# Two items of each mixture kept on the chip, and another order of the sums at the end of the second mixture

## The diff under test

The last two items stay on the chip: ScalarE and VectorE move both into 64 late rows, whose place is now in `xT` (layer 0) or `tok` (layer 1), and the comparisons that make `late_pick` are twice as wide. GpSimd waits for one store fewer before the gathers. In layer 1 TensorE puts the tokens and the late rows of both tiles ahead of the gathered rows, and weights the first half of tile 1 too, so that VectorE's two adds on tile 1 are gone.

```diff
@@ constants and views
+LATE = 2 * SLOTS
-        late_eq, late_pick = view(1440, 6, SLOTS), view(1952, 3, SLOTS)
-        late_pickT = view(6656, 3 * P, rows=SLOTS)
-        y_late = view(0, D, rows=SLOTS)
+        late_eq, late_pick = view(1440, 6, LATE), view(1952, 3, LATE)
+        late_pickT = view(6656, 3 * P, rows=LATE)
+        def y_late(l):
+            return xT[:, :, :].rearrange("p c t -> p (c t)")[0:LATE, 0:D] if l == 0 else tok[0:LATE, 2, :]
@@ GpSimd, ahead of the gathers
-                pool.wait_ge(sem(f"y_stored{l}_0"), ((n + 1) >> 1) * 16)
-                pool.wait_ge(sem(f"y_stored{l}_1"), (n >> 1) * 16 + 16)
+                pool.wait_ge(sem(f"y_stored{l}_0"), (n >> 1) * 16)
+                pool.wait_ge(sem(f"y_stored{l}_1"), ((n + 1) >> 1) * 16)
@@ TensorE, combine
                 tokens(1, 0)
                 pe.wait_ge(sem("late_pick_moved"), l + 1)
                 pe.wait_ge(sem("items_over"), l + 1)
-                pe.wait_ge(sem("y_late_ready"), 4 * l + 4)
+                pe.wait_ge(sem("y_late_ready"), 8 * l + 8)
+                if l == 1:
+                    tokens(1, 1)
                 late_rows(0, 0, True).then_inc(sem("half_ready"), 1)
                 late_rows(0, 1, False)
                 pe.wait_ge(sem("weights_turned"), 6 if l == 0 else 10)
-                weighted_rows(0, 1).then_inc(sem("half_ready"), 1)
-                late_rows(1, 0, True).then_inc(sem("half_ready"), 1)
-                tokens(1, 1)
-                late_rows(1, 1, False)
-                weighted_rows(1, 1).then_inc(sem("half_ready"), 1)
+                if l == 0:
+                    weighted_rows(0, 1).then_inc(sem("half_ready"), 1)
+                    late_rows(1, 0, True).then_inc(sem("half_ready"), 1)
+                    tokens(1, 1)
+                    late_rows(1, 1, False)
+                    weighted_rows(1, 1).then_inc(sem("half_ready"), 1)
+                else:
+                    late_rows(1, 0, False)
+                    late_rows(1, 1, False)
+                    weighted_rows(0, 1).then_inc(sem("half_ready"), 1)
+                    weighted_rows(1, 0).then_inc(sem("half_ready"), 1)
+                    weighted_rows(1, 1).then_inc(sem("half_ready"), 1)
@@ ScalarE, end of mixture
-                m = n - 1
+                m = n - 2
...
-                act.wait_ge(sem(f"h_ready{l}"), n + 1)
...
-                for q in range(2):
-                    move(y_late[:, q * 256:(q + 1) * 256], ps[SLOTS * q:SLOTS * (q + 1), 1, 0:256]).then_inc(sem("y_late_ready"), 1)
+                for i in range(2):
+                    act.wait_ge(sem(f"h_ready{l}"), n + i)
+                    act.activation(hs[64:128, :], ps[0:64, 0, 0:256], ACT.Silu).then_inc(sem(f"silu_ready{l}"), 1)
+                    act.wait_ge(sem(f"xg_ready{l}"), n + i)
+                    move(xg, ps[:, 2, 0:256]).then_inc(sem(f"xg_moved{l}"), 1)
+                    act.wait_ge(sem(f"y_ready{l}"), n + i)
+                    for q in range(QUARTERS - 2 * i):
+                        move(y_late(l)[SLOTS * i:SLOTS * (i + 1), q * 256:(q + 1) * 256],
+                             ps[SLOTS * q:SLOTS * (q + 1), 1, 0:256]).then_inc(sem("y_late_ready"), 1)
@@ VectorE, routing: late_eq and late_pick over LATE slots instead of SLOTS
-                step(dve.tensor_scalar(begun, table[:, EXPERTS:EXPERTS + 1], -float(SLOTS), 2.0 * SLOTS, ALU.mult, ALU.add))
+                step(dve.tensor_scalar(begun, table[:, EXPERTS:EXPERTS + 1], -float(SLOTS), 3.0 * SLOTS, ALU.mult, ALU.add))
...
@@ VectorE, combine
-                    first = rows_of[l][j][:, 0, 0:512] if j < 2 else ps[0:rows_in(j), sum_bank(j, 0), :]
+                    first = rows_of[l][j][:, 0, 0:512] if j + l < 2 else ps[0:rows_in(j), sum_bank(j, 0), :]
...
                 add(0, 0)
                 add(0, 1)
                 stats(0)
-                add(1, 0)
                 if l == 0:
-                    add(1, 1)
+                    for c in range(2):
+                        add(1, c)
                 finish(0)
-                if l == 1:
-                    add(1, 1)
                 stats(1)
                 finish(1)
```

More of the change, by code:

```diff
@@ L94, in make_constants @@
     put("fold", np.tile(np.eye(ROWS), (P // ROWS, 1)))
-    put("slot", np.arange(SLOTS)[None])
+    put("slot", np.arange(LATE)[None])
     put("earlier", np.tril(np.ones((4, 4)), -1).reshape(1, 16))
@@ L454, in _ @@
                     + [hold("m_ready0", 4), hold("m_ready0", 8)])
-            sp.wait_ge(sem("y_late_ready"), 4)
+            sp.wait_ge(sem("y_late_ready"), 8)
             for n, (b, w) in enumerate(((KB, a["kv_w_k"]), (VB, a["kv_w_v"]), (QB, a["attn_w_q"][0]), (OB, a["attn_w_o"][0]))):
@@ L599, in late_rows @@
                     return pe.matmul(ps[0:rows, sum_bank(j, half), :], late_pickT[:, j * P:j * P + rows],
-                                     y_late[:, half * 512:(half + 1) * 512], start=False, stop=final)
+                                     y_late(l)[:, half * 512:(half + 1) * 512], start=False, stop=final)
                 def weighted_rows(j, half):
@@ L782, in turn_late_pick @@
                 for j in range(TILES[l]):
-                    last = pe.matmul(ps[0:SLOTS, LATE_BANK[l], j * P:(j + 1) * P], late_pick[:, j, :], ident, start=True, stop=True)
+                    last = pe.matmul(ps[0:LATE, LATE_BANK[l], j * P:(j + 1) * P], late_pick[:, j, :], ident, start=True, stop=True)
                 last.then_inc(sem("late_pick_turned"), 1)
@@ L1171, in move_late_pick @@
                     act.wait_ge(sem("late_pick_turned"), l + 1)
-                    move(late_pickT[:, 0:TILES[l] * P], ps[0:SLOTS, LATE_BANK[l], 0:TILES[l] * P]).then_inc(sem("late_pick_moved"), 1)
+                    move(late_pickT[:, 0:TILES[l] * P], ps[0:LATE, LATE_BANK[l], 0:TILES[l] * P]).then_inc(sem("late_pick_moved"), 1)
                 def diagonals():
@@ L1632, in post_and_route @@
                     eq = late_eq[:, c * n:(c + 1) * n, :]
-                    step(dve.tensor_tensor(eq, cst("slot").unsqueeze(1).broadcast_to([P, n, SLOTS]),
-                                           rk2[:, c, :].unsqueeze(2).broadcast_to([P, n, SLOTS]), ALU.is_equal))
-                    step(dve.tensor_tensor(eq, eq, last_dim(wts[:, c, 0:n], n, SLOTS), ALU.mult))
+                    step(dve.tensor_tensor(eq, cst("slot").unsqueeze(1).broadcast_to([P, n, LATE]),
+                                           rk2[:, c, :].unsqueeze(2).broadcast_to([P, n, LATE]), ALU.is_equal))
+                    step(dve.tensor_tensor(eq, eq, last_dim(wts[:, c, 0:n], n, LATE), ALU.mult))
                 dve.tensor_tensor(late_pick[:, 0:n, :], late_eq[:, 0:n, :], late_eq[:, n:2 * n, :], ALU.add).then_inc(sem("late_pick_ready"), 1)
@@ L1650, in pick_item @@
                 for c in range(2):
-                    ins = dve.tensor_tensor(eq[:, c], cst("slot").unsqueeze(1).broadcast_to([P, n, SLOTS]),
+                    ins = dve.tensor_tensor(eq[:, c], cst("slot")[:, 0:SLOTS].unsqueeze(1).broadcast_to([P, n, SLOTS]),
                                             pos2[:, c, 0:n].unsqueeze(2).broadcast_to([P, n, SLOTS]), ALU.is_equal)
@@ L1679, in mixture @@
                 for q in range(2, QUARTERS):
-                    dve.tensor_copy(y_late[:, q * 256:(q + 1) * 256], ps[SLOTS * q:SLOTS * (q + 1), 1, 0:256]).then_inc(sem("y_late_ready"), 1)
+                    dve.tensor_copy(y_late(l)[SLOTS:LATE, q * 256:(q + 1) * 256], ps[SLOTS * q:SLOTS * (q + 1), 1, 0:256]).then_inc(sem("y_late_ready"), 1)
             def combine(l):
```

## The program it belongs to

```python
def hier_moe(x2d, w_group, b_group, w_expert, b_expert, w1, w3, w2):
    ...
    e_w, e_idx = lax.top_k(e_prob, TOP_K)            # TOP_K = 2
    w = (g_w * e_w).astype(x2d.dtype)
    combine = jnp.sum(jax.nn.one_hot(flat_idx, N_EXPERTS, dtype=x2d.dtype) * w[..., None], axis=1)
    def expert_step(acc, p):
        w1e, w3e, w2e, c = p
        h = jax.nn.silu(x2d @ w1e) * (x2d @ w3e)
        return acc + c[:, None] * (h @ w2e), None
    ...
# in each layer:
h = layernorm(ALPHA * h + m, ...)
f = hier_moe(h ...)
h = layernorm(ALPHA * h + f, ...)
```

## The kernel as it stood

| what | value |
|---|---|
| median of 3 runs | 753.56 us (752.69 to 754.97) |
| the profiled execution: its own time, its span | 755.76 us, 753.9 us |
| TensorE (PE) busy | 687.5 us, 91% of the span |
| VectorE (DVE) busy | 304.4 us, 40% |
| ScalarE (ACT) busy | 210.5 us, 28% |
| GpSimd (POOL) busy | 18.2 us, 2% |
| moved by DMA | 176.42 MB, mean 234 GB/s |
| mean granted clock of TensorE | 0.969 of full speed |

### Its profile

One profiled execution on the slowest core, in us unless ns is written; L12 is line 12 of the kernel. 1 busy time (PEld: TensorE's weight loads), 2 busy tenths in 40 slices (PEclk: granted clock), 3 DMA queues, 4 the chain that ended last, 5 costly groups with the idle time before them and its releaser, 6 DMA issues.

```text
span 753.9 us, 18759 instructions
## 1 busy us (share of the span) xinstructions
PE 687.5 (91%) x7539; PEld 422.6 (56%) x7540; DVE 304.4 (40%) x925; ACT 210.5 (28%) x546; POOL 18.2 (2%) x22
## 2 busy tenths in 40 slices
PE   6999899978998989988599999999997999998985
PEld 5888457753555555544237846856554555554541
DVE  0799842266222222222154401777348222212226
ACT  1551342052222222221042101477511222222212
POOL 0000000020000000000200000000000000000001
PEclk9999899989999999999798999999998999999999
DMA  9999330512799899999999900000109976925944
GB/s 294 360 390 387 100 138 7 203 72 59 299 352 399 291 371 379 358 358 357 327 360 387 347 1 0 2 1 1 55 2 365 396 277 217 405 103 200 406 167 166
DMA packets 87246, 176.42 MB, mean 234 GB/s; under 512 B 7824, under 2 KB 21881, under 8 KB 87209
## 3 DMA queue, kind: packets, MB, share of 16 engines
q1 hardware_dynamic: 73200, 158.41, 57.3%
q0 software_dynamic: 2528, 9.57, 3.5%
q10 hardware_dynamic: 11481, 7.94, 3.4%
HBM read 164.11 MB, written 11.80 MB: 233 GB/s over the span
## 4 chain that ended last, share of the span: by engine, by line
PE 68%; DMA 17%; DVE 6%; ACT 4%; issue 3%; ACTq 2%; POOL 1%; SPq 0%; DVEq 0%; POOLq 0%
PE ps L755 15%; DMA ring<-in_moe_w 14%; PE ps L776 8%; PE ps L546 7%; PE ps L669 4%; PE ps L909 4%; PE ps L885 4%; PE ps L976 3%; PE ps L727 3%; PE ps L641 2%; PE ps L652 2%; PE ps L738 2%; PE ps L823 2%; PE ps L579 1%; PE ps L944 1%
## 5 line engine op out<-in xcount | busy, mean ns | idle before, releaser
L755 PE MATMUL ps<-ring,work 128*32 128x256 f32 x2816 | 164.8, 386 | 20.3 <-issue 10.3
L755 PEld LDWEIGHTS ps<-ring,work 128*32 128x32 f32 x2816 | 96.3, 111 | 83.4 <-issue 33.5
L1069 ACT ACTIVATE work<-ps 128x256 f32<-128x256 f32 (+6 forms) x148 | 53.3, 374 | 227.6 <-PE ps L776 101.5
L1671 DVE TENSOR_TENSOR work<-work,ps 64x256 f32<-64x256 f32 x44 | 18.7, 424 | 197.1 <-ACT work L1188 177.4
L776 PE MATMUL ps<-ring,work 128*32 128x256 f32 x1408 | 89.9, 384 | 0.9 <-DMA ring<-in_moe_w 0.9
L1405 DVE SCALAR_TENSOR_TENSOR work<-work,wdw 128x272 f32<-128x272 f32 x150 | 65.2, 500 | 1.0
L727 PE MATMUL ps<-tok,work 128*32 128x256 f32 (+1 forms) x928 | 64.6, 385 | 0.4 <-DVE work L1655 0.4
L546 PE MATMUL ps<-xT,ring 128*128 128x272 f32 x256 | 61.9, 406 | 1.1 <-DMA ring<-in_conv_w_pw 1.1
L776 PEld LDWEIGHTS ps<-ring,work 128*32 128x32 f32 x1408 | 38.9, 109 | 36.6 <-DVE work L1673 13.0
L546 PEld LDWEIGHTS ps<-xT,ring 128*128 128x128 f32 x256 | 50.3, 197 | 12.0 <-DVE xT L1382 1.1
L1188 ACT ACTIVATE work<-ps 64x256 f32<-64x256 f32 x42 | 15.8, 376 | 94.9 <-PE ps L755 94.9
(11 more groups left out here) (273 smaller groups left out, 715.9 us busy)
## 6 DMA issues: line engine op xcount, KB each, us to landing
ring<-in_moe_w SPq DMA_DIRECT2D x120, 1024.0 KB, 12.0
ring<-in_conv_w_pw SPq DMA_DIRECT2D x12, 1024.0 KB, 12.0
ybuf<-work ACTq DMA_DIRECT2D x42, 128.0 KB
ybuf<-const POOLq DMA_DIRECT2D x2, 2560.0 KB, 10.9
ring<-in_kv_w_k SPq DMA_DIRECT2D x4, 1024.0 KB, 14.0
ring<-in_kv_w_v SPq DMA_DIRECT2D x4, 1024.0 KB, 11.5
ring<-in_attn_w_q SPq DMA_DIRECT2D x4, 1024.0 KB, 10.8
ring<-in_attn_w_o SPq DMA_DIRECT2D x4, 1024.0 KB, 10.8
```

Of the source, the lines that this page charges most:

```text
L755: last = pe.matmul(ps[SLOTS * q:SLOTS * (q + 1), 0, 0:256], xTg[:, k, :], w[:, k, (q % 2) * 256:(q % 2 + 1) * 256], start=(k == 0), stop=( ...
L1069: return act.activation(dst, src, ACT.Copy)
```

## A guess before measuring

Transfers were taken to bound the first mixture's end, PE's back-to-back products the second's. The sum was 753.6 + 4.5 (weights) + 1.2 (second end) = 759.3 us, stated as 759.0 us, range 755.2 to 761.5 us.

## On the chip

Change in run time: +0.84%.

The changed kernel takes 761.25 us (median of 4 runs, 760.82 to 762.72), beside 753.88 us of the kernel before (4 runs, 752.69 to 754.97). The ratio is 1.0084 with a 95% interval from 1.0062 to 1.0106: the change makes the kernel slower by 7.4 us. The profiled execution's span grows from 753.9 to 760.9 us.

A forecast was written before the change was run, and what follows sets the result against it.

The forecast's parts named there:

- The weights' delay: End of the first mixture: gathers started near 359 us make the last expert's weights land 4.5 us later.
- the dropped store: End of the first mixture: a store saved gives back some 0.4 us by the queue's rate.
- The end of the second mixture: Layer 1's combine: first tile's second half 2.3 us later, partly won back by VectorE; end about 1.2 us later.
- The routing: At routing, the wider late rows cost VectorE tenths of a microsecond, beside PE's work.
- The strongest way to no slowdown: Both mixture ends: gathers don't delay weights, removed adds cover longer products; about 754 us; chance within 0.3% 0.20.

## Afterwards

### Why the prediction was right, and which terms were off

**The main cause.** The kernel became 7.4 us slower because, at the end of the first mixture, six gathers of 2.2 MB moved from just behind the last expert's weights to in front of them. With two items kept on the chip the gathers no longer wait for the last store, and start at 360.87 instead of 370.72 us. In that stretch TensorE waits for weights and the DMA engines are full (in the kernel before, too, their busy share was 1.01 from 359.20 to 365.00 us; the profile's share comes out a little over 1 when they are full), as the stretches of the changed kernel show (stretch, its length, TensorE's busy time and instructions, its granted clock as a share of full speed, share of the DMA engines, GB/s):

```profile
366.00:376.70 10.70, 2.64 (x28) 0.66 1.00 379
376.70:383.20 6.50, 6.41 (x62) 0.54 0.19 74
```

The weights that end TensorE's wait come 5.3 us later. With these gathers alone held back until those weights were in, and all else of the change kept, the kernel took 754.36 us beside 755.28 us of the kernel before in the same series of runs: the loss was gone. And with nothing of the change but a plain read of 2.1 MB put into the same stretch, the kernel before took 759.38 us, 4.1 us more.

The forecast was 759.0 us, that is 5.4 us slower, with a range up to 761.5 us. The measured 761.25 us lies just inside it, because two terms were too small: the delay of the weights and one that was not in the sum.

The gathers are issued by GpSimd and the weights by SyncE, on different queues, and still one delayed the other by about its full size. The Trainium skill says in "DMA: Bandwidth & Descriptors", section "Issuing engines are not separate DMA queues", that transfers started by ScalarE, SyncE or GpSimd all run on the same 16 DMA engines and interleave. The traces agree: the last piece of weights took 17.15 us with all gathers early, 13.25 with two of them and 10.47 with none.

**The weights' delay, forecast 4.5 us: right in mechanism, too small.** The 2.2 MB were priced at 6.1 us by the rate of their queue (whose bytes are for more than half two plain fills of `ybuf`) and then cut to 4.5 us, on the argument that the last gathers would trail the weights. They started at 360.87 us, where the forecast was near 359 us, because the store they wait for took 11.2 us and not 9.7, and still they delayed the weights by about their full price. That cut was the step that failed: the weights landed 5.3 us later, and 0.3 us of this was there before the piece began. Between no gather early and all of them early the piece grew by 6.7 us, so the gathers cost their whole price and a little more. For the dropped store the sum gave back 0.4 us. Without that store and without early gathers the piece was 1.7 us shorter than before, so that may have been too little.

**A term that the sum had left out: TensorE's clock, 1.1 us.** After the longer idle time TensorE stays slow for longer. In every trace it was already slow ahead of this wait: the 32 products before it took 3.64 us, where 32 such products took 1.93 us at 353.06 us in the kernel before. There TensorE then waited 2.84 us, and the granted clock of the next 5.4 us was 0.68 of full speed:

```profile
371.40:376.80 5.40, 5.33 (x62) 0.68 0.79 266
```

In the changed kernel it had waited 8.15 us, and over the same 62 records the clock was 0.54, close to the lower of its two levels (1.2 GHz), so that they took 6.41 instead of 5.33 us. With the gathers held back it had waited only 1.71 us, the clock was 1.00, the upper level (2.4 GHz), and those records took 3.69 us. The second line is from the kernel with two gathers early:

```profile
368.60:372.50 3.90, 3.69 (x62) 1.00 0.52 173
368.30:373.60 5.30, 5.05 (x62) 0.72 0.53 173
```

That kernel is the exception: it had waited 4.29 us, longer than the kernel before, and its 62 records took less, 5.05 us. So the loss does not simply grow with the wait, and what else sets it stays open. After the long waits it was there each time: with the plain read TensorE waited 7.88 us and the records took 6.35 us, with the order and adds of before put back it waited 8.31 us and they took 6.19 us. In the changed kernel the late transfer was thus paid twice.

The gain in clock with the gathers held back did not last either: some 25 us later the 16 products with the router's weights took 3.10 us there, at a granted clock of 0.63, and 2.01 us in the kernel before (from the two chains of waits, first with the gathers held back):

```profile
393.77 3.10 PE ps L891 x16
398.04 2.01 PE ps L872 x16
```

From the landing of the weights to layer 1's first projection that kernel was only 0.4 us shorter (28.90 and 29.26 us). Why the clock fell there was not tested.

**The end of the second mixture, forecast 1.2 us: right, measured 0.9 us.** The forecast was that the first tile's second half would come 2.3 us later, since one product of tokens and three pairs stand ahead of it, and that VectorE would win part of this back by two adds saved. Counted from the turning of the late picks, VectorE took that half 1.9 us later (8.20 instead of 6.26 us), and from there to the second tile's aggregate it won 1.1 us back, so the stretch from the turned late picks to that aggregate grew from 12.95 to 13.82 us. VectorE's idle time of 2.29 us before the half is another number than the forecast's 2.3 us, and only by chance close to it. With the order and the adds of before put back, and the gathers still early, the stretch was 12.49 us. So the new order costs 1.3 us, and the early gathers, which the forecast gave nothing for here, give 0.5 us back: VectorE's wait of 1.24 us for the gathered rows is gone.

**The routing, forecast to cost nothing: not contradicted.** From layer 1's first projection, over the wider comparisons of layer 1, and on to the turning of its late picks, the changed kernel was 0.3 us shorter than before. The same stretch of the kernel before with a plain read added, which has none of the wider comparisons, was 0.5 us shorter, so 0.3 us is within what traces differ by.

**The strongest way to no slowdown** was that the gathers would pass between the weights' packets without delay. With the DMA engines at a busy share of 1.00 there was no idle time for the gathers to pass through. The other half of it, that the saved adds cover the longer chain of products, did not come either: the end took 0.9 us more.

**What stays open.** With the gathers held back, the kernel was a little faster than before (0.998, 0.9963 to 0.9997) in spite of the slower end. The piece of weights was 1.7 us shorter than in the kernel before, more than the 0.4 us of a 128 KB store by the forecast's rate. Whether the dropped store gives all of it was not isolated. The changed kernel was timed in one series and the tests in another, each beside the kernel before, so the 7.4 us and the loss that the tests took away were not measured side by side.

### What to carry to other kernels

A wait that looks like a loss on an idle engine may be what keeps its transfers out of a stretch where the DMA engines are full. Before a transfer is made to start earlier, look at what moves at that time and who waits for it: bytes that nobody needs yet, in front of bytes that the busiest engine needs now, cost about their full size. In the same way, putting products that are ready ahead of those that may be late only helps where the late ones are late; here it delayed the result that the next engine was waiting for.

### What the runs showed of the hardware

A store of 128 KB that was issued at 349.66 us, with the DMA engines full of weights (busy share 1.02), let GpSimd go on only 11.2 us later. In the kernel before, one issued at 728.38 us, with the engines at a busy share of 0.46, let it go on after 4.9 us. A plain read of 2.1 MB that GpSimd issued at 357.97 us into the full engines took 16.5 us to land.

Indirect gathers took the engines about as long per byte as a plain read did. With 2.23 MB gathered early and the last store dropped, the last piece of weights took 17.15 us, and 17.61 us in a second such kernel; with 2.1 MB read plainly and that store of 0.13 MB kept, so as many bytes in all, it took 17.17 us.

Traces began the last piece of weights at 354.98 to 359.51 us, and those of the second series alone at 354.98 to 358.04 us. The runs of the kernel before in that series span 4.0 us (753.21 to 757.21). So lengths of stretches told more here than single totals.
